# ScalarE makes silu as one function; the spreading product of the near inverse has 196 columns

## The edit

Silu of k, q and v becomes one function of ScalarE, with scale 2.0, that writes kT, qT and va itself; the three products of VectorE for it go away. The same holds for the convolution's norm at the end of a layer, eight tiles of it. Silu of k waits until the last product of the head before has read kT, and silu of q until that head's square of q is made. In the first head of a layer silu of k and q stands behind the three exponentials of the decays. A one-element exponential opens each head on ScalarE. The tile "own" holds 7 by 7 instead of 8 by 8 entries for each block, so its product has 196 columns instead of 256.

```diff
-DVE_STEPS = ["hs", "kT", "qT", "dmin", "skE", "rden", "bnk2", "neg", "NT", "vT", "diag", "cin", "own"]
+DVE_STEPS = ["hs", "dmin", "skE", "rden", "bnk2", "neg", "NT", "diag", "cin", "own"]
...
-ACT_STEPS = ["thk", "thq", "thv", "ksq", "eg", "decT", "kd", "near"]
+ACT_STEPS = ["kT", "qT", "vT", "ksq", "eg", "decT", "kd", "near"]
...
+        first = sb("first", [1])
...
-        own = X[:, 256:256 + SIDE * wide].rearrange("p (r f) -> p r f", r=SIDE)
+        side_1 = SIDE - 1
+        own = X[:, 256:256 + NC * side_1 * side_1].rearrange("p (r c i) -> p r c i", r=side_1, c=NC)
...
-        rows = bank[2][:, 0:SIDE * wide].rearrange("p (r c i) -> p c r i", r=SIDE, c=NC)
+        rows = bank[2][:, 0:NC * side_1 * side_1].rearrange("p (r c i) -> p c r i", r=side_1, c=NC)
...
                     elif name == "kt":
-                        ve("kT")
+                        ac("kT")
...
                     elif name == "kq":
-                        ve("qT")
+                        ac("qT")
...
                     elif name == "vt":
-                        ve("vT")
+                        ac("vT")
...
-                        mm(bank[2][:, 0:SIDE * wide], cst[:, I_LV, :], own.rearrange("p r f -> p (r f)")).then_inc(*pe_dn.step(name))
+                        mm(bank[2][:, 0:NC * side_1 * side_1], cst[:, I_LV, :], own.rearrange("p r c i -> p (r c i)")).then_inc(*pe_dn.step(name))
...
                     hi(Rd, c0 + 7)
-                    silu_halves(rd)
                     negative(c0 + 7)
                     dense_steps(4, *dense)
                     hi(Rd, c0 + 8)
                     ab_exps()
                     negative(c0 + 8)
+                    silu_halves(rd)
                     front(rd)
...
-                    act.wait_ge(pe_dn.sem, pe_dn.after(rd - 1, "xtf"))
+                    act.wait_ge(pe_dn.sem, pe_dn.after(rd - 1, f"p{NC - 1}"))
                     act.wait_ge(ve_ds.sem, ve_ds.after(rd, "k3"))
-                    nc.scalar.activation(Y[:, :], ka[:, :], ACT.Tanh).then_inc(*ac_dn.step("thk"))
-                    nc.scalar.activation(X[:, :], qa[:, :], ACT.Tanh).then_inc(*ac_dn.step("thq"))
+                    nc.scalar.activation(kT[:, :], ka[:, :], ACT.Silu, scale=2.0).then_inc(*ac_dn.step("kT"))
+                    act.wait_ge(ac_dn.sem, ac_dn.after(rd - 1, "qsq"))
+                    nc.scalar.activation(qT[:, :], qa[:, :], ACT.Silu, scale=2.0).then_inc(*ac_dn.step("qT"))
...
-                    nc.scalar.activation(thv[:, :], va[:, :], ACT.Tanh).then_inc(*ac_dn.step("thv"))
+                    nc.scalar.activation(va[:, :], va[:, :], ACT.Silu, scale=2.0).then_inc(*ac_dn.step("vT"))
...
+                    nc.scalar.activation(first[:, :], pw[:, 0, 0:1], ACT.Exp)
                     pe_("kt")
...
-                    nc.scalar.activation(cth[k % 2][:, :], hb[k % 4][:, :], ACT.Tanh).then_inc(cth_done, 1)
...
+                    nc.scalar.activation(cth[k % 2][:, :], hb[k % 4][:, :], ACT.Silu, scale=2.0).then_inc(cth_done, 1)
...
-                        act_of("k", ka, kT, Y)
-                        act_of("q", qa, qT, X)
...
-                        act_of("v", va, va, thv)
...
-                def c_silu(k):
-                    dve.wait_ge(cth_done, l * 8 + (k + 1))
-                    stt(out=hb[k % 4][:, :], in0=cth[k % 2][:, :], scalar=1.0, in1=hb[k % 4][:, :], op0=ALU.add, op1=ALU.mult).then_inc(cp_done, 1)
```

More of the change, by code:

```diff
@@ L297, in trunk @@
         cn_done = sem("cn_done")
-        cp_done = sem("cp_done")
         ab_h = sem("ab_h")
@@ L1019, in dense_steps @@
                         if t == 0:
-                            act.wait_ge(ve_dn.sem, ve_dn.after(l * 8 + 7, "vT"))
+                            act.wait_ge(ac_dn.sem, ac_dn.after(l * 8 + 7, "vT"))
                             act.wait_ge(pe_dn.sem, pe_dn.after(l * 8 + 7, "vt"))
@@ L1027, in dense_steps @@
                         nc.scalar.activation(dst[:, SC - 1:], bk[:, :], ACT.Copy).then_inc(*ac_ds.step(f"{n}_raw"))
-                        act.wait_ge(ve_dn.sem, ve_dn.after(rd - 1, f"{n}T"))
+                        act.wait_ge(ac_dn.sem, ac_dn.after(rd - 1, f"{n}T"))
                         if n == "v":
@@ L1211, in _, with c_silu @@
                 head((Rt, 0, None), l * 8 + 7, (Rh + 9, 15))
-                def c_tanh(k):
+                def c_silu(k):
                     act.wait_ge(cn_done, l * 8 + (k + 1))
                     if k >= 2:
-                        act.wait_ge(cp_done, l * 8 + (k - 1))
-                    nc.scalar.activation(cth[k % 2][:, :], hb[k % 4][:, :], ACT.Tanh).then_inc(cth_done, 1)
-                c_tanh(0)
+                        act.wait_ge(clo_v, l * 8 + (k - 1))
+                    nc.scalar.activation(cth[k % 2][:, :], hb[k % 4][:, :], ACT.Silu, scale=2.0).then_inc(cth_done, 1)
+                c_silu(0)
                 for k in range(KT):
                     if k < KT - 1:
-                        c_tanh(k + 1)
-                    act.wait_ge(cp_done, l * 8 + (k + 1))
-                    nc.scalar.activation(c_hi[:, k, :], hb[k % 4][:, :], ACT.Copy).then_inc(chi_done, 1)
+                        c_silu(k + 1)
+                    act.wait_ge(cth_done, l * 8 + (k + 1))
+                    nc.scalar.activation(c_hi[:, k, :], cth[k % 2][:, :], ACT.Copy).then_inc(chi_done, 1)
                     if k == 1:
@@ L1660, in near_blocks @@
                         me("cin")
-                        tt(own, c_in.rearrange("p (r f) -> p r f", r=1).broadcast_to([P, SIDE, wide]),
-                           unit_col.rearrange("p (r f) -> p r f", f=1).broadcast_to([P, SIDE, wide]), ALU.mult).then_inc(*ve_dn.step("own"))
+                        shape = [P, side_1, NC, side_1]
+                        tt(own, c_in.rearrange("p (r c i) -> p r c i", r=1, c=NC)[:, :, :, 1:SIDE].broadcast_to(shape),
+                           unit_col[:, 0:side_1].rearrange("p (r c i) -> p r c i", c=1, i=1).broadcast_to(shape), ALU.mult).then_inc(*ve_dn.step("own"))
                     def near_inverse(behind):
@@ L1667, in near_inverse @@
                         k = SIDE - 1
-                        stt(out=c_out[:, :, 0:k], in0=rows[:, :, 0:k, k], scalar=unit_col[:, k:k + 1],
+                        stt(out=c_out[:, :, 0:k], in0=rows[:, :, 0:k, k - 1], scalar=unit_col[:, k:k + 1],
                             in1=unit_col[:, 0:k].rearrange("p (c i) -> p c i", c=1).broadcast_to([P, NC, k]), op0=ALU.mult, op1=ALU.add).then_inc(*ve_dn.step(f"z{k}"))
@@ L1672, in near_inverse @@
                             prod = part[:, 0:NC * k].rearrange("p (c i) -> p c i", c=NC)
-                            tt(prod, rows[:, :, 0:k, k], c_out[:, :, k:k + 1].broadcast_to([P, NC, k]), ALU.mult).then_inc(*ve_dn.step(f"z{k}p"))
+                            tt(prod, rows[:, :, 0:k, k - 1], c_out[:, :, k:k + 1].broadcast_to([P, NC, k]), ALU.mult).then_inc(*ve_dn.step(f"z{k}p"))
                             put(behind.get(k, ()))
@@ L1694, in head @@
                         ts(hs[:, :, :], hsc[:, hn, :, :], 1.0, None, ALU.mult).then_inc(*ve_dn.step("hs"))
-                        def act_of(n, src, dst, th):
-                            ac(f"th{n}")
-                            stt(out=dst[:, :], in0=th[:, :], scalar=1.0, in1=src[:, :], op0=ALU.add, op1=ALU.mult).then_inc(*ve_dn.step(f"{n}T"))
-                        act_of("k", ka, kT, Y)
-                        act_of("q", qa, qT, X)
                         late_tap()
@@ L1794, in c_norm @@
                     if k >= 4:
-                        dve.wait_ge(clo_v, l * 8 + (k - 3))
+                        dve.wait_ge(cth_done, l * 8 + (k - 3))
                     stt(out=hb[k % 4][:, :], in0=c_all[:, k, :], scalar=pcol[:, k, PR_CN:PR_CN + 1], in1=bank[6][:, :],
                         op0=ALU.mult, op1=ALU.mult).then_inc(cn_done, 1)
-                def c_silu(k):
-                    dve.wait_ge(cth_done, l * 8 + (k + 1))
-                    stt(out=hb[k % 4][:, :], in0=cth[k % 2][:, :], scalar=1.0, in1=hb[k % 4][:, :], op0=ALU.add, op1=ALU.mult).then_inc(cp_done, 1)
                 def c_rest(k):
                     dve.wait_ge(chi_done, l * 8 + (k + 1))
-                    tt(c_lo[:, k, :], hb[k % 4][:, :], c_hi[:, k, :].bitcast(F32), ALU.subtract).then_inc(clo_v, 1)
+                    tt(c_lo[:, k, :], cth[k % 2][:, :], c_hi[:, k, :].bitcast(F32), ALU.subtract).then_inc(clo_v, 1)
                 def gated(n):
@@ L1822, in _ @@
                 for k in range(KT):
-                    if k < KT - 1:
-                        c_silu(k)
                     if k + 2 < KT:
                         c_norm(k + 2)
-                    elif k == KT - 2:
-                        c_silu(KT - 1)
                     c_rest(k)
```

## The program it belongs to

```python
qkv = jax.nn.silu(causal_depthwise_conv(qkv, qkv_conv_w))
q, k, v = jnp.split(qkv, 3, axis=-1)
q = l2norm(q) * (HEAD_DIM_DN ** -0.5)
k = l2norm(k)
o = gated_delta_chunked(q, k, v, g, beta)     # exp of cumulated decays, triangular solve per chunk
o = rmsnorm(o, head_norm) * silu(g_out)
y_a = o @ w_a_out
c = val * sigmoid(gt)
c = causal_depthwise_conv(c, dw_conv_w) + dw_conv_b
c = jax.nn.silu(rmsnorm(c, conv_norm))
y_b = c @ w_b_out
merged = sigmoid(gate_a) * y_a + sigmoid(gate_b) * y_b
```

## Where the time went without the edit

| | us |
|---|---|
| median of 3 runs | 2680.63 |
| lowest, highest | 2680.46, 2680.91 |
| profiled execution, its own time | 2680.78 |
| its span | 2679.0 |
| TensorE busy | 2665.4 (99%) |
| VectorE busy | 1590.5 (59%) |
| ScalarE busy | 1100.6 (41%) |
| GpSimd busy | 265.8 (10%) |

### Profiler output for the unedited kernel

The page is one execution under the profiler, slowest core; times in us unless marked ns, Lnnn a source line. Parts: engine busy times, 40 slices in busy tenths (PEclk is TensorE's granted clock), DMA queues, the critical chain, the costliest instruction groups (busy, mean ns, idle before and its releaser), DMA issues.

```text
span 2679.0 us, 35216 instructions
## 1 busy us (share of the span) xinstructions
PE 2665.4 (99%) x12744; PEld 2216.4 (83%) x12744; DVE 1590.5 (59%) x2685; ACT 1100.6 (41%) x1817; POOL 265.8 (10%) x243
## 2 busy tenths in 40 slices
PE   9999999999999999999999999999999999999998
PEld 7888878888888888888888888788888888888887
DVE  6554358999985345553355543689999834455532
ACT  4222247777753232222222222477777523322222
POOL 0000022122220010000000000222212100100000
PEclk9999999999999999999999999999999999999999
DMA  4233336565553223333323233455656432223331
GB/s 169 94 95 102 99 91 149 130 154 132 135 136 102 94 94 96 101 95 95 103 95 94 94 94 102 104 142 125 149 128 161 99 118 94 95 94 99 93 96 66
DMA packets 85209, 295.02 MB, mean 110 GB/s; under 512 B 10224, under 2 KB 10992, under 8 KB 85104
## 3 DMA queue, kind: packets, MB, share of 16 engines
q1 hardware_dynamic: 68112, 235.72, 27.7%
q0 software_dynamic: 16704, 57.68, 11.5%
q10 hardware_dynamic: 288, 0.27, 0.0%
HBM read 233.86 MB, written 2.10 MB: 88 GB/s over the span
## 4 chain that ended last, share of the span: by engine, by line
PE 95%; DVE 3%; issue 1%; ACT 0%; DMA 0%; DVEq 0%; SPq 0%; POOLq 0%; POOL 0%
PE bank L466 94%; DVE cacc L1569 1%; PE bank L665 1%; PE bank L713 1%; DVE X L1673 1%; DVE X L1676 0%; DVE bank L1679 0%; ACT X L1110 0%; DMA xT<-in_x 0%; DVE X L1668 0%; PE bank L486 0%; DVE h_lo L1296 0%; DVE csum L1590 0%; DVE c_all L1572 0%; DVE y L1371 0%
## 5 line engine op out<-in xcount | busy, mean ns | idle before, releaser
L1271 DVE TENSOR_TENSOR w_lo<-raw,w_hi 128x1024 fp32r<-128x1024 f32 x342 | 422.7, 1237 | 535.6 <-ACT w_hi L879 535.5
L879 ACT ACTIVATE w_hi<-raw 128x1024 fp32r<-128x1024 f32 x446 | 469.5, 1054 | 651.2 <-PE bank L466 651.2
L466 PE MATMUL bank<-h_hi,w_hi 128*128 128x512 f32 x1504 | 587.4, 391 | 1.0 <-issue 0.5
L466 PE MATMUL bank<-h_hi,w_lo 128*128 128x512 f32 x1504 | 585.6, 389 | 0.0
L466 PE MATMUL bank<-h_lo,w_hi 128*128 128x512 f32 x1504 | 585.3, 389 | 0.0
L466 PE MATMUL bank<-g_hi,w_lo 128*128 128x512 f32 x928 | 380.7, 410 | 0.0
L466 PE MATMUL bank<-g_hi,w_hi 128*128 128x512 f32 x928 | 378.1, 407 | 0.0
L466 PE MATMUL bank<-g_lo,w_hi 128*128 128x512 f32 x928 | 369.2, 398 | 0.0
L1569 DVE SCALAR_TENSOR_TENSOR cacc<-c_raw,ncol,cacc 128x512 f32<-128x512 f32 x464 | 334.5, 744 | 2.6 <-ACT cacc L1128 2.2
L466 PEld LDWEIGHTS bank<-h_hi,w_hi 128*128 128x128 f32 x1504 | 282.3, 188 | 62.6 <-issue 2.2
L466 PEld LDWEIGHTS bank<-h_hi,w_lo 128*128 128x128 f32 x1504 | 282.3, 188 | 59.1
(11 more groups left out here) (260 smaller groups left out, 3267.3 us busy)
## 6 DMA issues: line engine op xcount, KB each, us to landing
raw<-in_w_in SPq DMA_DIRECT2D x128, 512.0 KB, 3.7
w_lo<-raw POOLq DMA_DIRECT2D x104, 512.0 KB, 5.3
raw<-in_ffn_w_up SPq DMA_DIRECT2D x88, 512.0 KB, 3.4
raw<-in_ffn_w_gate SPq DMA_DIRECT2D x87, 512.0 KB, 3.5
raw<-in_ffn_w_down SPq DMA_DIRECT2D x64, 512.0 KB, 3.5
raw<-in_ffn_w_down SPq DMA_DIRECT2D x32, 384.0 KB, 3.1
raw<-in_w_a_out SPq DMA_DIRECT2D x16, 512.0 KB, 3.5
raw<-in_w_b_out SPq DMA_DIRECT2D x16, 512.0 KB, 3.6
```

The source lines that it names most:

```text
L466: return nc.tensor.matmul(o, a, b, start=start, stop=stop, **kw)
L879: nc.scalar.activation(w_hi[c % SLOTS][:, :], raw[c % SLOTS][:, :], ACT.Copy).then_inc(hi_done, 1)
L1271: tt(w_lo[c % SLOTS][:, :], raw[c % SLOTS][:, :], w_hi[c % SLOTS][:, :].bitcast(F32), ALU.subtract).then_inc(lo_v, 1)
```

## On the chip

Run time stayed within half a per cent, up by 0.19%.

| | before | after |
|---|---|---|
| median of 19 runs, us | 2680.74 | 2686.14 |
| lowest, highest | 2680.46, 2681.01 | 2684.79, 2686.72 |
| span of the profiled execution | 2679.0 | 2684.3 |
| VectorE busy | 1590.5 | 1552.0 |
| ScalarE busy | 1100.6 | 1142.9 |

The ratio is 1.0019, 95% interval 1.0013 to 1.0026: slower by 5.4 us, which is 0.2% of the time. VectorE lost 38.5 us of work and ScalarE took on 42.3 us.

The account below looks back on a forecast made before the run. The prediction took TensorE, busy 99% of the span, to bound the kernel. 2680.6 us - 1.6 (narrower spreading product) + 4 (first-head stalls) = 2683; it forecast 2682.5 us, range 2677.5 to 2690.

Parts of the forecast that it names:

- TensorE bounds the kernel, and VectorE's relief buys nothing: Whole kernel: TensorE is busy 99% of the span, so the 0.68 us products leaving VectorE gain nothing by themselves.
- The product of 196 columns saves 0.10 us a head, 1.6 us in all: Spreading product on TensorE: 196 of 256 columns take 0.33 instead of 0.43 us, in each of 16 heads.
- Two loads a head, hidden in the steady heads: ScalarE: about two table loads of 1.28 us a head, 32 in all; steady squares up to 0.4 us late, no stall.
- the loads would also stall the steady heads: Steady heads: if lateness also passes the 0.56 us slack, 0.4 us a head, 6 us more, 2689 us; no separate chance.
- The first head of a layer stalls: First head of each layer: loads and silu of k, q, v put the first square near 416.1 instead of 413.36.
- Stall of 2 us a layer, 4 us in all: First head of each layer: TensorE stalls about 2 us, taking 6.1 us from first square to "own" and 0.7 us slack.
- the 0.7 us of slack: First head of each layer: slack assumed when sizing TensorE's stall at about 2 us a layer.
- The sum, 2683 us: Whole kernel: 2680.6 us, less 1.6 for the narrower product, plus 4 for the first-head stalls.
- Within 0.2%, at a chance of 0.70: Whole kernel: time within 0.2% of the kernel before, chance 0.70, against faster 0.07 and slower 0.23.

## Looking back

### Why the prediction was right, and where it was off

The change made the kernel 5.4 us slower (2686.14 against 2680.74 us). The main cause is the two activation-table loads, 1.28 us each, that silu brings into the first head of each layer, where ScalarE has no idle time to hide them. With tanh and VectorE's products put back in those two heads only, the kernel took 2679.83 us. With tanh in place of silu in all heads and nothing else moved (it computes other values, but has no load in any head), it took 2679.29 us, and TensorE's idle in the two heads fell from 5.7 to 0.5 us.

**TensorE bounds the kernel, and VectorE's relief buys nothing.** Right. VectorE lost 38.5 us of work. The kernel before with only the narrower spreading product came to 2678.80 us and to 47.15 to 47.20 us from head to head, as the whole change did. The kernel that had the relief and no load in any head took 2679.29 us, which is not less, so the relief adds nothing to that. It did shorten the way from the first square of k to "own" (the operand of the spreading product) in a steady head, from 6.06 to 5.80 us, off TensorE's path.

**The product of 196 columns saves 0.10 us a head, 1.6 us in all.** Right in size. Alone it gained 1.7 us (2680.49 to 2678.80); the product takes 0.34 instead of 0.43 us. From head to head it is 0.14 us less; the other 0.05 us is not explained.

**Two loads a head, hidden in the steady heads.** Right. There were 16 and 16 of them, 41.0 us, and the fourteen steady heads show one new wait of TensorE, 0.34 us, which is there without the loads too (0.35). The squares of k came 0.27 us late (up to 0.4 was forecast). "own" ended 0.54 us ahead of its product, as before (0.56). That the loads would also stall the steady heads, for 6 us more, did not come about. The Trainium skill, page "ScalarE: Activation LUTs", section "Table sets: the hidden batching unit", says that tables are loaded as sets and that exp and tanh share one. The trace agrees: tanh for silu took away every load of the heads. The same page of the Trainium skill, section "What ACT_TABLE_LOAD costs", gives 1283 ns for the load, which is what the trace has, and about 2.66 us with a drain for a whole switch; here the next activation started 0.01 us behind the load (412.71 to 412.72) and the load 0.01 us behind the activation before it. From the start of that activation to the start of the next it was 2.35 us (410.37 to 412.72), against 0.95 without a load (410.38 to 411.33 in the kernel before). So the switch cost 1.4 us, the load and the 0.1 us by which two activations overlap otherwise, and the measurement decides.

**The first head of a layer stalls.** Right in mechanism. With both loads and silu of k, q and v ahead of it, its first square of k was forecast near 416.1 us and came at 416.30, instead of 413.36. The forecast's own terms (411.43, two loads of 1.28 and four activations of 0.6) add up to 416.4; the activations overlap a little.

**Stall of 2 us a layer, 4 us in all.** Mis-sized: TensorE idled 0.73 us before the turn of kT (the four products that transpose it) and 2.14 us before the spreading product, 2.87 us, and 5.7 us in both layers. The step that failed is the 0.7 us of slack that was taken in the first head without a row for it. The timeline of the kernel before has it plainly:

```profile
418.82 0.42 DVE L1661 TENSOR_TENSOR X<-X,cst 128x256 f32<-128x256 f32 x1
...
419.03 0.40 PE L466 MATMUL bank<-g_lo,w_hi 128*128 128x512 f32 x1
419.30 0.30 PEld L466 LDWEIGHTS bank<-X,cst 128*128 128x128 f32 x2 [0.31 <-DVE X L1661]
```

"own" ended at 419.24. The projection product ahead of it started at 419.03 and costs 0.23 us, so TensorE was free for the spreading product at 419.26, and its weight load had idled 0.31 us for "own": the slack was nil. Of the 2.94 us by which the first square came later, 2.82 us reached the spreading product (422.12 instead of 419.30).

**The sum, 2683 us, and the forecast of 2682.5.** 3.6 us below the measured time, though inside the range of 2677.5 to 2690. Half a microsecond went in the step from the sum to the forecast, and the slack accounts for 1.7 us. The rest is a thing that the forecast did not have at all: behind the 2.14 us of idle TensorE's granted clock fell from 2.4 to 1.2 GHz in the first head of layer 0. The 19 executions form two groups: eight with a mean granted clock of 0.999 (2684.79 to 2685.47 us, median 2685.04) and eleven with 0.998 (2686.09 to 2686.72, median 2686.47). The difference is 1.4 us. The profiled execution is the median one and of the second group, and its stretch at half clock cost 1.6 us against the same stage of layer 1. The ledger: 2680.74 - 1.7 + 5.7 + 1.4 = 2686.1 us, against 2686.14 measured; the 0.34 us wait of the third head is not in it, so it closes to about 0.3 us. The clock's share is read from one trace and from these groups; no run changed the clock alone.

**Within 0.2%, at a chance of 0.70.** The median is 0.20% above the one before, and the interval of the ratio, 1.0013 to 1.0026, has the border of that class inside it, so the runs do not tell on which side the kernel is. A stall in the steady heads had been named as what could bring it to that border; the first heads and the clock did. Where the median lies hangs in part on luck: without the low clock it would be near 2685.0, which is 0.16% above, and eleven of the 19 executions had it.

The Trainium skill, page "TensorE: Matmul & The Clock Gate", section "Part 1: The HAM clock gate (the "warmup" mystery)", says that "the default state is throttled, and activity releases the throttle". The trace of layer 0 agrees, with 1.00 before the idle, 0.50 behind it and 1.00 again while the products run on; behind the equal idle of layer 1 the clock stayed at 1.00.

### What to carry to other kernels

Before swapping a function of ScalarE for one of another table set, count the switches and look at each place by itself: 28 loads in steady heads cost nothing that shows, because most of each fell where ScalarE waited anyway and the rest (0.27 us) did not reach TensorE, while four loads in two start-up heads made up 5.2 of the 5.7 us of idle (0.5 us was left with no load there). Slack has to be read at each such place, from the end of the operand to the start of its product; the steady state's slack says nothing of the first round. A stall on TensorE can cost more than its length, since the clock may be low when the products go on: here 1.4 us in eleven of 19 executions.

### What was not expected of the hardware

- An idle of 2.14 us in a TensorE stream that was busy for 99% of the span was followed by half clock in layer 0, and one of 2.15 us in layer 1 of the same execution was not. By the groups of times and mean clocks, eleven of 19 executions had such a stretch. Behind the idles inside the layers of 0.87 us or less no trace here has it.
- The table load did not wait for the semaphore that its activation waited for: it started at 646.06, right behind the activation before it, while silu of k began only at 647.62, 0.27 us behind the load's end, when the last product with kT (started at 647.20) had let it go.
- Tanh needed no load, neither behind exp nor behind silu (at 414.30 a tanh follows silu of v at once). Going between silu and exp took one each way, 16 and 16 in the heads.
